# One product of 512 columns for u high against x high and x low, with the halves added by VectorE

**Profiler page.** One profiled execution on the slowest core, in us unless ns is written; L12 is line 12 of the kernel. 1 busy time (PEld: TensorE's weight loads), 2 busy tenths in 40 slices (PEclk: granted clock), 3 DMA queues, 4 the chain that ended last, 5 costly groups with the idle time before them and its releaser, 6 DMA issues.

```text
span 2848.2 us, 47958 instructions
## 1 busy us (share of the span) xinstructions
PE 2650.1 (93%) x16279; PEld 2386.7 (84%) x16279; DVE 1795.8 (63%) x3357; ACT 1301.0 (46%) x1915; POOL 779.0 (27%) x786
## 2 busy tenths in 40 slices
PE   7779997899899988999999999799978999999998
PEld 5669975799798877899999998688877899999997
DVE  5667845578556998555555555446998555555555
ACT  4455544555444155444444444344155444444443
POOL 0200001200000200255555554130201355555554
PEclk9879997899999999999999999869999999999999
DMA  5125542246555412666666665405412666666664
GB/s 190 44 75 177 180 147 71 75 151 184 161 163 168 138 51 76 190 185 185 185 188 185 186 185 176 133 23 161 130 44 84 188 186 184 188 184 187 185 184 146
DMA packets 171999, 421.50 MB, mean 148 GB/s; under 512 B 13840, under 2 KB 68557, under 8 KB 171646
## 3 DMA queue, kind: packets, MB, share of 16 engines
q1 hardware_dynamic: 162894, 412.82, 47.8%
q10 hardware_dynamic: 9008, 7.37, 0.9%
HBM read 419.06 MB, written 1.08 MB: 148 GB/s over the span
## 4 chain that ended last, share of the span: by engine, by line
PE 77%; DVE 14%; issue 3%; ACT 2%; POOL 2%; DVEq 1%; ACTq 0%; SPq 0%; DMA 0%; POOLq 0%
PE PS L441 24%; PE PS L443 24%; PE PS L442 24%; DVE oh L1853 3%; PE PS L622 1%; DVE oh L1850 1%; POOL arena L1936 1%; DVE arena L1816 1%; PE PS L623 1%; DVE arena L1452 1%; DVE arena L1461 1%; DVE arena L1820 1%; DVE lo L1319 1%; DVE arena L1750 1%; DVE arena L1754 1%
## 5 line engine op out<-in xcount | busy, mean ns | idle before, releaser
L1319 DVE TENSOR_TENSOR lo<-raw,hi 128x1024 fp32r<-128x1024 f32 x732 | 1007.6, 1381 | 799.2 <-ACT hi L905 797.6
L905 ACT ACTIVATE hi<-raw 128x1024 fp32r<-128x1024 f32 x732 | 765.6, 1054 | 511.1 <-PE PS L443 484.5
L441 PE MATMUL PS<-xh,hi 128*128 128x256 f32 x2784 | 791.4, 284 | 3.2 <-DVE xl L1367 3.2
L443 PE MATMUL PS<-xh,lo 128*128 128x256 f32 x2784 | 791.4, 284 | 0.0
L442 PE MATMUL PS<-xl,hi 128*128 128x256 f32 x2784 | 791.3, 284 | 0.0
L441 PEld LDWEIGHTS PS<-xh,hi 128*128 128x128 f32 x2784 | 537.3, 193 | 13.4 <-issue 4.5
L442 PEld LDWEIGHTS PS<-xl,hi 128*128 128x128 f32 x2784 | 537.3, 193 | 7.9
L443 PEld LDWEIGHTS PS<-xh,lo 128*128 128x128 f32 x2784 | 537.0, 193 | 0.0
L441 PE MATMUL PS<-hi,Ah 128*128 128x512 f32 x1024 | 404.2, 395 | 10.8 <-DVE lo L1319 7.1
L443 PE MATMUL PS<-hi,Al 128*128 128x512 f32 x1024 | 404.8, 395 | 0.0
L442 PE MATMUL PS<-lo,Ah 128*128 128x512 f32 x1024 | 404.4, 395 | 0.0
(11 more groups left out here) (221 smaller groups left out, 3174.7 us busy)
## 6 DMA issues: line engine op xcount, KB each, us to landing
raw<-in_peer_u SPq DMA_DIRECT2D x256, 512.0 KB, 3.6
raw<-in_peer_v SPq DMA_DIRECT2D x256, 512.0 KB, 4.3
raw<-in_ffn_w_up SPq DMA_DIRECT2D x88, 512.0 KB, 3.6
raw<-in_ffn_w_down SPq DMA_DIRECT2D x44, 512.0 KB, 4.3
raw<-in_peer_w_q SPq DMA_DIRECT2D x32, 512.0 KB, 4.5
raw<-in_da_w_qkv SPq DMA_DIRECT2D x24, 512.0 KB, 4.3
raw<-in_conv_w_in SPq DMA_DIRECT2D x24, 512.0 KB, 4.1
raw<-in_attn_w_qkv SPq DMA_DIRECT2D x12, 512.0 KB, 4.4
```

Of the source, the lines that this page charges most:

```text
L441: pe.matmul(o, ah, bh, start=start, stop=False)
L443: return pe.matmul(o, al, bh, start=False, stop=stop)
L905: cp.activation(hi[:, s, 0:size], raw[:, s, 0:size], ACT.Copy).then_inc(hi_made, 1)
L1319: V.tensor_tensor(lo[:, s, 0:size], raw[:, s, 0:size], hi[:, s, 0:size].bitcast(F32), ALU.subtract).then_inc(lo_made, 1)
```

**Timings so far.**

| what | before |
|---|---|
| median of 3 runs | 2836.87 us (2836.17 to 2836.88) |
| profiled execution, its own time | 2849.97 us |
| its span | 2848.2 us |
| TensorE matmul busy | 2650.1 us (93%) |
| TensorE weight loads busy | 2386.7 us (84%) |
| VectorE busy | 1795.8 us (63%) |
| ScalarE busy | 1301.0 us (46%) |
| GpSimd busy | 779.0 us (27%) |
| mean granted clock | 0.956 |
| chain that ended last | PE 77%, DVE 14%, issue 3%, ACT 2%, POOL 2% |

**Task.**

```python
def expert_block(args):
    xc, ic, gc = args
    u = jnp.take(u_tab, ic, axis=0)
    h = jnp.einsum("cd,ced->ce", xc, u)
    a = gc.astype(xc.dtype) * jax.nn.gelu(h, approximate=False)
    return jnp.einsum("ce,ced->cd", a, jnp.take(v_tab, ic, axis=0))
```

**Change tried.** The high and low parts of x become two halves of one tensor xx (at the addresses they had). In `hidden`, the two products that have hi as weights become one with 512 moving columns, which puts hi*xh in the first 256 columns of the PSUM bank and hi*xl in the second 256; lo*xh is added to the first half. VectorE then adds the halves from PSUM into gl in SBUF (`add_parts`), and ScalarE takes the GELU there in place. `add_parts` for group i stands on VectorE ahead of the low parts of the two blocks whose slots hidden(i) and values(i-1) free. TensorE now waits on `h_summed` where it waited on `gelu_made` to reuse a bank.

```diff
-        xh = sb("xh", [P, KD, T], F32R)
-        xl_at = here[0]
-        xl = sb("xl", [P, KD, T], F32R)
+        xl_at = here[0] + KD * T * 4
+        xx = sb("xx", [P, 2, KD, T], F32R)
+        xh, xl = xx[:, 0], xx[:, 1]
...
                     if i >= LEAD + 2:
-                        pe.wait_ge(gelu_made, h0 + i - 1 + exa)
+                        pe.wait_ge(h_summed, h0 + i - 1 + exa)
...
-                        m = mm3(PS[:, 6 + i % 2, 0:T], hi[:, s, w], lo[:, s, w], xh[:, k, :], xl[:, k, :],
-                                k == 0, k == KD - 1)
+                        both = PS[:, 6 + i % 2, :].rearrange("p (c t) -> p c t", c=2)
+                        pe.matmul(both, hi[:, s, w], xx[:, :, k, :], start=k == 0, stop=False)
+                        m = pe.matmul(both[:, 0, :], lo[:, s, w], xh[:, k, :], start=False, stop=k == KD - 1)
...
-                    act.wait_ge(split_used, u_block(layer, i) + 1 + 2 * exa)
-                    act.wait_ge(S("a_made"), a0 + i - 1 + exa)
-                    cp.activation(gl[:, i % 2, :], PS[:, 6 + i % 2, 0:T], ACT.Gelu).then_inc(S("gelu_made"), 1)
+                    act.wait_ge(S("h_summed"), (P - LEAD) * layer + i - LEAD + 1 + exa)
+                    cp.activation(gl[:, i % 2, :], gl[:, i % 2, :], ACT.Gelu).then_inc(S("gelu_made"), 1)
...
+                def add_parts(i, ex=0):
+
+                    dve.wait_ge(split_used, u_block(layer, i) + 1 + 2 * ex)
+                    dve.wait_ge(S("a_made"), P * layer + i - 1 + ex)
+                    V.tensor_reduce(gl[:, i % 2, :], PS[:, 6 + i % 2, :].rearrange("p (c t) -> p t c", c=2), AX.X,
+                                    ALU.add).then_inc(S("h_summed"), 1)
...
+                with dve.Fori(0, (P - LEAD - 2) // 2, 1) as it:
+                    for x in range(2):
+                        add_parts(LEAD + x, it * 2)
+                        split(M + p0 + 2 * x, BLK, it * 4)
+                        split(M + p0 + 2 * x + 1, BLK, it * 4)
+                add_parts(P - 2)
+                split(B + 2 * P - 1)
+                add_parts(P - 1)
```

More of the change, by code:

```diff
@@ L652, in peer @@
                 a0 = layer * P
-                gelu_made, a_made = S("gelu_made"), S("a_made")
+                h_summed, a_made = S("h_summed"), S("a_made")
                 h0 = (P - LEAD) * layer - LEAD
@@ L661, in hidden @@
                     if i >= LEAD + 2:
-                        pe.wait_ge(gelu_made, h0 + i - 1 + exa)
+                        pe.wait_ge(h_summed, h0 + i - 1 + exa)
                     elif layer:
-                        pe.wait_ge(gelu_made, P - LEAD)
+                        pe.wait_ge(h_summed, P - LEAD)
                     s = n % RING
@@ L1891, in peer @@
                     split(M + LEAD - 13 + n)
[L1892 to L1897, removed]
-                    split(M + p)
+                def add_parts(i, ex=0):
[3 more added lines that the diff above has]
+                                    ALU.add).then_inc(S("h_summed"), 1)
+                for p in range(LEAD - 9, LEAD + 3):
+                    split(M + p)
+                p0 = LEAD + 3
+                with dve.Fori(0, (P - LEAD - 2) // 2, 1) as it:
[6 more added lines that the diff above has]
+                add_parts(P - 1)
                 nxt[0] = B + 2 * P
```

**After the run.** New time over old: 0.9976, so close to no change.

| what | before | after |
|---|---|---|
| median of 20 runs each | 2842.66 us (2836.17 to 2851.16) | 2835.28 us (2827.89 to 2846.12) |
| profiled execution, its own time | 2849.97 us | 2842.05 us |
| its span | 2848.2 us | 2840.3 us |
| TensorE matmuls, busy | 16279, 2650.1 us | 14647, 2641.5 us |
| VectorE busy | 1795.8 us (63%) | 2024.3 us (71%) |

The ratio of after to before is 0.9976 (95% interval 0.9966 to 0.9987): 6.8 us faster, with 3.7 to 9.7 us in the interval.

A forecast was written before the change was run, and what follows sets the result against it. The prediction took TensorE's number and pace of products to bound the expert loops. From 2836.9 us it took 12 us for joined products and added 2 us at the layer ends: about 2826 us, range 2815 to 2833.

The forecast's parts named there:

- TensorE sets the time of the loops: In the expert loops TensorE is busy 100 of 100 us, so the number and pace of its products count.
- hidden products of 512 columns gain 0.0075 us a pair: In each hidden pass, 0.2392 us becomes 0.2317 us, 8 times a pass, 204 passes: about 12 us gained.
- the sum on VectorE lies off TensorE's path but for the two layer ends: Between hidden and values, the added step delays TensorE only at each layer's end: 2 x 0.9, about 2 us.
- the reduction: VectorE's sum over 512 elements, estimated at 0.6 to 0.7 us from 4.42 us for 4096 elements.
- The slack before the values pass: Al ends at about 1610.3, values begins at 1611.04: some 0.7 us remain and TensorE doesn't wait.
- The strongest case for a slower end: Al stretches or the reduction doubles; TensorE waits some 0.2 us each round: 29 us, 2866 us; chance of slower 0.07.
- what the loops gain is what the kernel gains: Whole kernel: the sum had only loop terms, 12 us gained and 2 us lost, none for other stages.
- my two terms: Expert loops: about 12 us gained by joined products, about 2 us lost at the layer ends.
- the base: Time of the whole kernel before the change, taken as 2836.9 us, from which the forecast was summed.
- The direction, faster: Whole kernel: faster, chance 0.80, against 0.13 for within 0.2% and 0.07 for slower.
- it is over 0.2%: Whole kernel: a change within 0.2% was its own outcome, chance 0.13, apart from faster at 0.80.

**Why the prediction was wrong.**

**That TensorE sets the time of the loops, and that hidden products of 512 columns gain 0.0075 us a pair: right.** TensorE is busy for all 100 of 100 us in both kernels. The pass of 24 products took 2.87 us, the one of 16 takes 2.81 us. With two products of 256 columns put back and the sum on VectorE kept, the two loops took 12.3 us more than in the changed kernel, for 1632 more products: 7.5 ns each, where I had forecast 12 us. This is the main cause of the measured gain. The Trainium skill (TensorE: Matmul & The Clock Gate, "Wait — 56ns, not 53.3ns?") tells of about 2.5 ns that each matmul costs besides its columns at full clock. In this stream a product less is worth 7.5 ns, and it takes a weight load away with it; the measurement decides. Whether it is the same cost, and how much of it is the load's, is not shown.

**That the sum on VectorE lies off TensorE's path but for the two layer ends: right.** I had estimated 0.6 to 0.7 us for the reduction from a longer one; it took 0.69 us. The table of VectorE's costs in the Trainium skill (VectorE: DVE Perf Modes, on the TRN2 errata) gives 120 cycles and one for each element for a source in PSUM; for the 512 elements read that would be (120 + 512)/0.96 = 658 ns, an estimate that is 5% short of the 692 ns measured. The slack before the values pass fell to 0.8 us (I had said 0.7), and TensorE waited in no round. With the sum alone, and the products as before, the two loops became 1.5 us longer; I had put 2 us on it. It is all at the two layer ends: in the changed kernel TensorE's wait there is 1.73 us, and it was 0.96 us. The strongest case for a slower end, GpSimd's Al stretched by more overlap with VectorE, didn't occur: Al took 1.60 us before and after. It was VectorE's own low parts that stretched, from 1.51 to 1.78 us on average, and TensorE never had to wait for them in these loops.

**A step that failed: that what the loops gain is what the kernel gains.** The sum had only terms from the loops, and the stages outside them stood at nothing without a reason. The loops gained 1158.6 - 1147.8 = 10.8 us, in both traces of the changed kernel and against three traces without the change, and my two terms for them were 12 - 2 = 10 us. (The sum 2836.9 - 12 + 2 is 2826.9 us; I wrote 2826.) The runs gained about 7 us. Some 4 us were lost in stages whose instructions the change doesn't touch. There TensorE's granted clock falls to 0.50, one of the two levels of the profile (1.2 GHz against 2.4), after stretches in which TensorE does little: between 12 and 20 us behind the first loop it was busy for 0.5 of 8 us, and the clock in the 6 us after that was 0.50. Where such low stretches fall in the work that follows depends on when the loop ends. With the kernel before and eight useless products, 1.8 us, added to its first loop, the time between the loops rose from 478.3 to 480.0 us and the kernel became 5 to 11 us slower. With the same products added to the changed kernel that time fell from 480.6 to 478.5 us, and the kernel was no slower in spite of them (0.4 us faster, from 2.7 us faster to 1.8 us slower); with its changed instructions it kept step with the kernel before to about 0.5 us all the way between the loops. So the kernel before happened to end its loop at a favourable point, and by these traces the changed one gave 1.7 to 2.3 us of its gain back between the loops. One place where it did lies 169 us behind the first loop: there TensorE made 15 products in 3.3 us at 0.50, where the kernel before made 30 at 1.00. The remaining 2 us or so of the difference are in the runs but not in my one or two traces of each kernel, and are open. The time between the loops varies by 6 to 7 us from trace to trace in either kernel (478.3 and 485.1 us before, 480.6 and 486.8 after). In the longer trace of before, one stretch of 20 us had the clock at 0.50, with 82 products instead of 128; what decides that is not shown. The Trainium skill says on the clock gate (TensorE: Matmul & The Clock Gate, "What's actually happening") that the monitor's window is free-running and doesn't start anew with a kernel. The traces agree in so far as the low stretches don't move along with the end of the loop: the second one behind it begins 17.1 us after it in the kernel before and some 15.5 us after it in the changed one.

**The other step that failed, and the larger part of the miss: the base.** I took the first three runs of before, all near 2836.9 us, for its time, with a spread of 0.7 us, although the profiled execution in the same table had taken 2849.97 us. Over twenty runs its median is 2842.66 us. In 69 more runs of that kernel, the 10 at or below 2837.1 us have a mean granted clock of 0.962 to 0.963, and the 54 between 2841.6 and 2846.1 us one of 0.955 to 0.960. My three runs all lay with the ten. The changed kernel's 2835.28 us lies above my range of 2815 to 2833 us: 5.8 us of its distance of 9.3 us from my 2826 us come from the base, 0.9 us from the slip in the sum, and 2.6 us from a gain of 7.4 us between the medians where my terms gave 10. As a difference, I forecast 10.9 us faster and measured 6.8 us (3.7 to 9.7). The direction, faster, was right. That it is over 0.2% holds for the middle value of 0.24%, but the interval reaches down to 0.13%.

**What to carry to other kernels.**

Where TensorE is busy without a gap and every product has its own weight load, two products of 256 columns with the same weights are worth joining into one of 512 if another engine has room for the sum: here 7.5 ns a pair. Don't count on the same price for shorter ones: two products of 128 columns in place of one of 256 cost 104 ns more, not 7.5. A gain of a few tenths of a per cent in one stage has to be looked for in that stage's own length, which here repeated to 0.03 us, since the stages behind it can give back or add as much when their idle times meet the clock at another point. Three runs close together are no safe base either where the kernel has stages in which the clock falls.

**What the runs showed of the hardware.**

- The loops' length repeats to 0.03 us from trace to trace (1158.59, 1158.58, 1158.56 us), while the time between the loops in the same work was 485.1, 478.3 and 478.4 us.
- Adding 1.8 us of work to a loop made a kernel 5 to 11 us slower in one case and not slower in the other.
- The GELU took 417 ns from SBUF in place and 384 ns from PSUM, for the same 256 elements.
- In these loops the weight loads of 128 columns stand no closer than 0.11 us, though each is shown with 0.19 us. Two products of 128 columns started 0.06 us apart, and the one after them only with its load.
- VectorE's low part of a block took 1.23 us while GpSimd was idle and 1.80 us beside its making of Ah and Al in the kernel before; Al took 1.60 us there and in the changed kernel, where the low parts take 1.78 us on average.
